# Paged sample attention in skewed order, with three weight slots in place of four

## What was changed

The quads of all sequences become one list of units. The part A of a unit (gathers, transposes, scores, exponential) is emitted ahead of part B (PV, sum) of the unit before. The bias of the next sequence is emitted before its first part A, thus ahead of the last PV of the present sequence. The exponentials get two buffers, the new tokens' scores one of their own. The weight ring goes from four slots to three.

```diff
-        NSLOT = 4
+        NSLOT = 3
...
+        pTsX = sb("pTsX", [128, 256], BF16); pTs2 = [pTs, pTsX]; pTs2B = [pTsB, Buf("pTsX")]
+        spN = sb("spN", [128, 64], F32); spNB = Buf("spN")
...
-                      for b in range(NSEQ):
+                      def sa_bias(b):
                           for pg in range(NPAGES):
...
-                          for qd in range(5):
-                              bo = ps_get()
-                              if qd < 4:
...
+                      def sa_A(b, qd):
+                          sl = (b * 4 + qd) % 2
+                          for pg in range(4):
+                              col = b * 16 + qd * 4 + pg
+                              P.dma("gpsimd", _I("indirect_dma_start",
+                                  out=Kt[sl][:, pg, :], out_offset=None, in_=cache_k,
...
+                              P.dma("gpsimd", _I("indirect_dma_start",
+                                  out=Vt[sl][:, pg, :], out_offset=None, in_=cache_v,
...
+                          for pp in range(2):
+                              tb_, tbB_ = tget()
...
+                                      T(_I("transpose", out=pbf[:, j, p2 * 128:(p2 + 1) * 128], in_=Kt[sl][:, pg, j * 128:(j + 1) * 128], identity=identb),
+                                        [KtB[sl], cstbB], [tbB_])
+                              V(_I("tensor_copy", out=KTs[sl][:, :, pp * 256:(pp + 1) * 256], in_=pbf), [tbB_], [KTsB[sl]])
+                          bs = ps_get()
...
+                                  T(_I("matmul", banks[bs][:, pg * 64 + j * 16:pg * 64 + j * 16 + 16], lhsT=KTs[sl][:, j, pg * 128:(pg + 1) * 128],
+                                       rhs=Qbd[:, j, b, :], start=True, stop=True), [KTsB[sl], QbdB], [bankB[bs]])
...
+                          ps_rel(bs)
+                          A(_I("activation", out=pTs2[sl][:], in_=spS[:], func=AF.Exp), [spSB], [pTs2B[sl]])
+
+                      def sa_B(b, qd):
+                          sl = (b * 4 + qd) % 2
+                          bo = ps_get()
+                          for h in range(NH):
+                              for pg in range(4):
+                                  T(_I("matmul", banks[bo][0:64, h * 8:(h + 1) * 8], lhsT=Vt[sl][:, pg, h * 64:(h + 1) * 64], rhs=pTs2[sl][:, pg * 64 + h * 8:pg * 64 + h * 8 + 8],
+                                       start=(pg == 0), stop=(pg == 3)), [VtB[sl], pTs2B[sl]], [bankB[bo]])
...
+                      def sa_new(b):
+                          bo = ps_get(); bs = ps_get()
...
+                      units = [(b, qd) for b in range(NSEQ) for qd in range(4)]
+                      sa_bias(0)
+                      sa_A(0, 0)
+                      for ui, (b, qd) in enumerate(units):
+                          if ui + 1 < len(units):
+                              nb, nq = units[ui + 1]
+                              if nq == 0:
+                                  sa_bias(nb)
+                              sa_A(nb, nq)
+                          sa_B(b, qd)
+                          if qd == 3:
+                              sa_new(b)
```

## The program it belongs to

```python
pk = cache_k[l][page_table].reshape(dec_b, past_len, N_HEADS, HEAD_DIM)   # 16 pages of 128 rows a sequence
pv = cache_v[l][page_table].reshape(dec_b, past_len, N_HEADS, HEAD_DIM)
pf = cache_logf[l][page_table].reshape(dec_b, past_len, N_HEADS)
...
c = jnp.cumsum(logf.astype(jnp.float32), axis=1)
s = jnp.einsum('bqhd,bkhd->bhqk', qblk, k32)
s = s + cqblk[..., None] - ckT[:, :, None, :]
s = jnp.where(kpos[None, None, None, :] <= qp[None, None, :, None], s, -jnp.inf)
p = jax.nn.softmax(s, axis=-1)
return jnp.einsum('bhqk,bkhd->bqhd', p, v32)
```

## Where the time went without the edit

| | |
|---|---|
| measured, median of 3 | 9268.1 us (9261.02 to 9330.51) |
| the profiled execution | 9242.77 us, span of its slowest core 9241.2 us |
| spans of the 8 cores | 9114.9 to 9241.2 us |
| busy: PE, DVE, ACT, POOL | 43%, 22%, 13%, 24% |
| chain that ended last | DMA 49%, PE 21%, issue 14%, DVE 9% |
| gathers on the chain | forget-logs 12%, K 11%, V 3% |
| GpSimd's time to issue a gather | 945 ns forget-logs, 938 ns K and V; 512 of each |
| stretches of sample attention | about 5015 to 6930 us and 7130 to 8950 us |

### Its profile

One profiled execution on the slowest core, in us unless ns is written; L12 is line 12 of the kernel. 1 busy time (PEld: TensorE's weight loads), 2 busy tenths in 40 slices (PEclk: granted clock), 3 DMA queues, 4 the chain that ended last, 5 costly groups with the idle time before them and its releaser, 6 DMA issues.

```text
span 9241.2 us, 69170 instructions; the slowest of 8 cores (9114.9 to 9241.2 us)
## 1 busy us (share of the span) xinstructions
PE 3960.0 (43%) x22280; PEld 1948.4 (21%) x22280; DVE 2012.9 (22%) x4076; ACT 1159.0 (13%) x2005; POOL 2200.7 (24%) x2410
## 2 busy tenths in 40 slices
PE   3555746667467567566656111111123211111113
PEld 1221312222212123122123111111113111111113
DVE  4232242321421322323223111111102111111100
ACT  1111121121221211321311000000000000000000
POOL 0111101102001011011012444444422444444431
PEclk7786866868768668568578555555555555555555
DMA  4573924728429248148157333333259333333348
GB/s 60 57 80 44 115 47 51 88 37 92 84 20 113 37 44 112 33 42 96 33 52 107 42 41 41 41 39 37 37 52 114 42 37 40 41 41 40 41 44 100
DMA packets 1086940, 534.58 MB, mean 58 GB/s; under 512 B 619644, under 2 KB 1065468, under 8 KB 1086076
## 3 DMA queue, kind: packets, MB, share of 16 engines
q0 software_dynamic: 1048160, 472.18, 45.0%
q1 hardware_dynamic: 38428, 57.99, 1.9%
HBM read 965.49 MB, written 34.43 MB: 108 GB/s over the span
## 4 chain that ended last, share of the span: by engine, by line
DMA 49%; PE 21%; issue 14%; DVE 9%; ACT 3%; POOL 2%; POOLq 0%; DVEq 0%; ACTq 0%; SPq 0%
PE pb L88 21%; DMA lfS<-cache_f,idxi 12%; DMA KVR<-cache_k,idxi 11%; DMA wsl<-w_in 8%; DMA wsl<-w_g 6%; DVE zb L88 4%; DMA KVR<-cache_v,idxi 3%; DVE rl L88 2%; DMA wsl<-w_a 2%; DMA wsl<-w_d 2%; POOL KVR L111 2%; DMA wsl<-w_b 1%; DMA wsl<-w_u 1%; DVE hT L88 1%; ACT pT L88 1%
## 5 line engine op out<-in xcount | busy, mean ns | idle before, releaser
L88 PE MATMUL pb<-hT,wsl 128*128 128x512 bf16 (+1 forms) x6560 | 1493.3, 400 | 1031.4 <-DMA wsl<-w_in 639.0
L88 PEld LDWEIGHTS pb<-hT,wsl 128*128 128x128 bf16 x6560 | 682.4, 114 | 1849.2 <-issue 1377.5
L111 POOL DMA_DIRECT2D wsl<-w_in x310 | 272.7, 880 | 3105.6 <-PE pb L88 2349.5
L88 PE MATMUL tb<-cstb,KVR 128*128 128x128 bf16 x2048 | 238.7, 310 | 1209.6 <-DMA KVR<-cache_k,idxi 1209.6
L111 POOL DMA_INDIRECT lfS<-cache_f,idxi x512 | 483.6, 945 | 1077.7 <-DMA lfS<-cache_f,idxi 1011.6
L111 POOL DMA_INDIRECT KVR<-cache_k,idxi x512 | 480.2, 938 | 716.8 <-DMA KVR<-cache_k,idxi 647.3
L88 ACT ACTIVATE f<-pb 128x512 f32<-128x512 f32 (+2 forms) x544 | 292.1, 540 | 2440.3 <-PE pb L88 2439.5
L88 PE MATMUL pb<-lfS,cst 128*128 128x128 f32 x128 | 37.2, 444 | 1194.0 <-DMA lfS<-cache_f,idxi 1194.0
L111 POOL DMA_INDIRECT KVR<-cache_v,idxi x512 | 480.3, 938 | 286.1 <-issue 163.0
L88 PEld LDWEIGHTS tb<-cstb,KVR 128*128 128x128 bf16 x2048 | 208.4, 144 | 1227.9 <-issue 1227.9
L88 ACT ACTIVATE pTs<-spS 128x256 bf16<-128x256 f32 x128 | 53.4, 417 | 3251.8 <-DVE spS L88 3251.8
(11 more groups left out here) (139 smaller groups left out, 4128.5 us busy)
## 6 DMA issues: line engine op xcount, KB each, us to landing
wsl<-w_in POOLq DMA_DIRECT2D x240, 256.0 KB, 4.7
wsl<-w_g POOLq DMA_DIRECT2D x110, 512.0 KB, 8.4
wsl<-w_u POOLq DMA_DIRECT2D x110, 512.0 KB, 6.5
wsl<-w_d POOLq DMA_DIRECT2D x80, 704.0 KB, 12.8
wsl<-w_in POOLq DMA_DIRECT2D x50, 1024.0 KB, 11.3
wsl<-w_o POOLq DMA_DIRECT2D x20, 1024.0 KB, 13.3
wsl<-w_c POOLq DMA_DIRECT2D x80, 128.0 KB, 3.2
stg<-xp SPq DMA_DIRECT2D x32, 256.0 KB, 3.3
```

Of the source, the lines that this page charges most:

```text
L88: getattr(e, fn[0])(*fn[1], **fn[2]).then_inc(sem, 1)
L111: getattr(e, fn[0])(*fn[1], **fn[2]).then_inc(sem, 16)
```

## A guess before measuring

The prediction took sample attention to run at the pace of the GpSimd queue's gathers. It added 285 us of V gather waits and 100 us for the lost weight slot to 9268, about 9650 us, range 9500 to 9780.

## Timing with the edit

The kernel now needs 6.4% more time.

The new kernel took 9853.18 us (median of 10 runs, 9836.39 to 9953.78) against 9264.56 us for the kernel before (10 runs). The ratio is 1.0638, with a 95% interval from 1.0602 to 1.0674: slower by 589 us, the way that was forecast but beyond the top of the range, 9780 us. The profiled execution took 9924.98 us, at the upper end of the runs, with a mean granted clock of 0.60 to 0.62 on its cores, where most of its other executions show 0.62.

The account below looks back on a forecast made before the run.

Parts of the forecast that it names:

- PV lay under the next quad's gathers already: Sample attention: TensorE's transposes, scores and PV on one quad fit under the next quad's gathers, so the overlap already happens.
- The wait: Sample attention: first V gather of a quad waits for PV of two quads before; about 9 us a sequence, 285 us.
- Its chain of steps: Sample attention, one quad: 5.8 us to the late V gather, 9.5 to last K gather, 3.2 to transposes; period 18.5 us.
- The weight ring: Every block: losing the fourth weight slot delays weight loads, 10 us for each of ten blocks, 100 us.
- the sum of the forecast: Whole kernel: 9268 + 285 (V gather waits) + 100 (lost weight slot), about 9650 us.
- The gates after prompt attention: After attention: second output-weight load cannot lie ready, third gate load starts behind it, 8.4 us later, not won back.
- The FFN: Where the FFN weights start: some microseconds more, inside the 10 us taken for each of ten blocks.
- The way to the other side: Whole kernel not slower: gathers catch up, spare slots hide the loss, 9300 us; within 1% 0.07, faster by over 1% 0.03.
- The forecast's own strongest case against itself: Sample attention: gathers catch up behind each stall, since K1 can leave right behind the late V0; part of the 9300 us case.
- the spare slots: Weight ring: spare slots hide the third slot's loss; part of the not-slower case at 9300 us.

## Looking back

### Why the forecast had the right direction and too small a size

**The main cause.** In the new order the gathers of sample attention wait for a V buffer. PV, the product of a quad's probabilities with its V pages (a quad is four pages), is emitted behind the transposes and scores of the next one, and those need the next K pages. So the V buffer comes free only when the K gathers of the next quad have landed and TensorE has worked through transposes, scores and PV. The gather that wants the buffer is the first V gather of the quad after, and everything behind it in the GpSimd queue waits too: 39 waits of 5.1 us between 5340 and 6940 us, where there had been one of 0.3 us. With the new order alone, on four weight slots, the kernel took 9675.12 us against 9308.27 us, 367 us or 11.5 us for each of 32 sequences. With a third V buffer added to that kernel it took 9273.41 us, ratio 0.9966 (0.9928 to 1.0003) to the kernel before. That is the whole of the order's cost, shown by a change to the buffer alone. The rest of the 589 us, some 225 us, is the lost weight slot.

**Nothing to be hidden.** The forecast said that PV lay under the next quad's gathers already. That was right: with the buffer given back, the new order ran as fast as the old, and no gain can be told. TensorE waits for K pages between quads either way (7.9 and 10.1 us ahead of two quads in the kernel before). What paces the stretch are sixteen forget-log gathers of 3.0 us each, one after the other, and the K and V gathers.

The Trainium skill (DMA: Bandwidth & Descriptors, Anatomy of one DMA) gives a DMA from GpSimd a fixed cost of about 2.0 us whatever its size. The trace agrees: forget-log gathers of 128 rows of 32 bytes wait 2.0 to 2.3 us each for the one before, on top of 0.94 us of issue.

**The wait was sized low.** The forecast put it at about 9 us a sequence, 285 us in all; 367 us were measured (300 to 424 by the interval). Its chain of steps held nearly: from transposes to the late V gather 6.0 us (forecast 5.8), from there to the last K gather 9.4 us (9.5), and from there to the next transposes 3.4 us (3.2). That makes 18.8 us in these rows where 18.5 was forecast, and 19.0 to 19.1 us on average over all quads with the new order. Before, a quad took 15.4 us on average. Three quads of a sequence stall (94 waits of GpSimd for TensorE ahead of V gathers on each core, over the whole execution, for 96 such quads), so the steps give 3 x 3.7 = 11 us a sequence, 350 us in all, where the forecast had 3 x 3.0 = 9 us. The half microsecond a quad that was missing from the period is most of the gap. What makes the remaining 17 us is not known; they lie well within the interval.

**The weight ring was the term that failed.** It was put at 100 us; with three slots and the old order the kernel took 9532.96 us, 225 us more (145 to 315 by the interval). With this term and that of the wait at their measured sizes, 225 and 367 us, the sum of the forecast gives about 9860 us, where 9853 was measured. Three things stand in the ring's term.

- The gates after prompt attention were right. The forecast was that the next gate load starts behind an output-weight load, 8.4 us later. It was seen as 7.6 us, and the eight stretches of the prompt grew from 1114 to 1179 us, 8.2 us each.
- The FFN was taken at some microseconds a block, inside the 10 us that covered gates and FFN together. With three slots the ring is full before TensorE begins with the FFN, and the loads rest (16.44 us in the rows read). The eight stretches took 1160 us with three slots, the old order and early gathers, against 1079, 1098 and 1119 us in the three kernels with four slots, at granted clocks from 0.935 to 0.949: 5 to 10 us each. TensorE was idle in them for 171 us, against 109 to 130. That the resting loads are the reason is read from these rows; no kernel changed this alone.
- The sample pass was missed outright. The forecast looked at who uses the slots, and not at who stands behind them in the queue. The Q load waits 56.14 us for the K weights' slot, and the forget-log gathers wait behind it though they need no slot. The first sequence of each layer starts some 54 us late: sample attention took 3567 us in place of 3460. Issued ahead of the Q load, with three slots kept, these gathers brought sample attention to 3456 us, back to that of the kernel before, and the time from 9532.96 to 9401.32 us. So some 110 to 130 of the 225 us are this path, on which the forecast spent nothing.

**The way to the other side.** That the gathers catch up behind each stall, for about 9300 us, did not happen. The forecast's own strongest case against itself was that the second K gather can leave right behind the late V gather. It does, 1.2 us behind it, but the V gathers into one buffer still go one at a time, 4.0 us apart (8087.55 to 8099.60 for three), so a late first one makes the last one late. Nor did the spare slots hide the lost one, as the 225 us show.

### What to carry to other kernels

Before moving work behind the next unit's loads, ask which buffer that work keeps occupied and which load wants it: a pipeline one step deeper needs one more buffer, or the loads stop (here 367 us without the third V buffer, none with it). When loads and gathers share one in-order queue, a smaller ring costs more than its own users lose; whatever stands behind a load that waits for a slot is late too (here 54 us in each of two layers). And if the stretch is paced by the gathers, and compute fits under them already, a deeper pipeline has nothing to win.

### What the runs showed of the hardware

TensorE's granted clock in one and the same stretch differed between executions, and between the two groups of four cores in one execution. The stretch is that of w_d in the last prompt layer, 176 matmuls with next to no waits (a few of their records are missing). In the kernel before, core 4 ran it at full clock (2.4 GHz for the whole window), and in the new kernel at a mean of 0.81. These are TensorE's rows and the windows, us, busy per engine, then granted clock, DMA share, GB/s, first before, then after:

```profile
4923.74 38.15 PE L88 MATMUL pb<-KVR,wsl 128*128 128x512 bf16 x172
...
4925.00:4961.00 36.00, 35.84 (x165) 16.33 (x167) 4.82 (x7) 4.41 (x7) 8.78 (x8) 1.00 1.55 175
```

```profile
5011.24 46.89 PE L88 MATMUL pb<-KVR,wsl 128*128 128x512 bf16 x172
...
5012.00:5057.00 45.00, 44.46 (x167) 18.29 (x170) 5.10 (x8) 4.41 (x7) 9.81 (x8) 0.81 1.23 124
```

The same matmuls take 38.15 and 46.89 us. In these executions it follows neither the number of weight slots nor the order. With three slots and the old order, core 2 ran the stretch at 1.00 and core 4 at 0.81 in the same execution:

```profile
5069.00:5106.00 37.00, 36.65 (x170) 16.33 (x169) 5.01 (x8) 4.41 (x7) 9.80 (x8) 1.00 1.40 149
```

```profile
5101.00:5147.00 46.00, 45.84 (x174) 18.62 (x172) 5.16 (x8) 4.41 (x7) 9.81 (x8) 0.81 1.23 131
```

The kernel with four slots, the new order and the third V buffer ran it at 0.81 on core 6:

```profile
4848.00:4890.00 42.00, 41.73 (x158) 17.40 (x160) 4.82 (x7) 4.41 (x7) 7.99 (x7) 0.81 1.33 143
```

What sets it stays open. It is worth up to some 9 us a stretch. A comparison of stretches between two executions has to look at the clock first: over the eight FFN stretches of the prompt the new kernel took 98 us more than the kernel before (1177 against 1079 us), and 81 of them are matmuls at a mean granted clock of 0.88 in place of 0.95.
